# Layer 1's experts in products of 512 columns on two column groups

## The chip, the cores and the metric

One core of one Trainium2 chip runs the whole model in one launch. The metric is the device time of one launch in microseconds; the kernel before takes 1791.99 us (median of three runs, 1791.86 to 1792.71). Everything is computed in float32. The engines are TensorE (matrix products, PE in the profile, PEld for its weight loads), VectorE (DVE), ScalarE (ACT), GpSimd (POOL) and SyncE (SP), which issues nearly all of the DMAs.

## The reference, cut to what matters

Two layers work on a stream of 256 latent tokens and one of 256 context tokens, 1024 features each. A layer has a token mixer and then a mixture of 16 experts. An expert chooses its tokens: in each stream it takes the 32 tokens with the largest affinity. The last layer leaves the context out, so layer 0 has 64 chosen tokens per expert (32 of each stream) and layer 1 has 32.

```python
cap = EC_FACTOR * n // N_EXPERTS                      # 2 * 256 // 16 = 32
aff = jax.nn.softmax((h @ w_router).astype(jnp.float32), axis=-1)
g, idx = lax.top_k(jnp.swapaxes(aff, 1, 2), cap)
xs = h[bidx, idx]
hid = jax.nn.silu(jnp.einsum('becd,edf->becf', xs, w1)) * jnp.einsum('becd,edf->becf', xs, w3)
y = jnp.einsum('becf,efd->becd', hid, w2) * g[..., None].astype(h.dtype)
return jnp.zeros_like(h).at[bidx, idx].add(y)
```

Each expert has three weight matrices of 1024x1024 floats, 12 MB in all; the 16 experts of a layer are 192 MB.

## The kernel before, in words

**Products of the experts.** The chosen tokens are the stationary operand, the weights the moving one. A layer has M tokens per expert (64 in layer 0, 32 in layer 1). The 128 columns of TensorE's array are cut into NT = 128 / M column groups, and the 1024 output features into as many pieces of NW = 1024 / NT columns; group j computes piece j on the PSUM partitions from M * j on. So layer 0 has two groups with products of 512 columns, and layer 1 has four groups with products of 256 columns. A result lies folded: M * NT = 128 partitions, NW columns.

**Loads.** A matrix comes in four loads of 1 MB (256 rows of the contraction, two for each of 128 partitions). The list `EXPERT_LOADS` numbers the 192 loads of a layer in the order of use: for each step e the eight loads of w1 and w3 of expert e (`expert_in`, line 1722), then the four of w2 of expert e - 1 (`expert_out`, line 1752). TensorE takes them with `next_slot`, which waits until the load has landed, and raises the semaphore `used` behind the last product of each load.

**Places.** Loads go into a ring of 7 slots, and some into spare places, memory that the layer no longer needs. In layer 1 the spare places take the loads 2, 5, 8 and so on to 44, every third one, 15 in all; each is used once. The others go round the ring in order: a load into a ring slot is issued by SyncE (line 581) when `used` shows that the slot's load before it has been read. `issue_order` puts the first 7 ring loads and the 15 spare ones ahead of all others, so 22 loads can be under way before TensorE has read one.

**Order on TensorE in step e.** First the products with w1 of expert e; then `turn_units` of expert e - 1: the hidden units, folded, are transposed (helper at line 974) in blocks of 128 columns, two blocks in layer 1 and four in layer 0, and ScalarE copies them to memory (line 1811, a helper); then the products with w3 of expert e; then those with w2 of expert e - 1. ScalarE applies Silu to the first product (line 2152), VectorE multiplies it with the second (line 2729). VectorE copies the folded y of an expert in four pieces of 32 partitions to its rows of Yg (line 2745). Experts are handled in groups of four: while one group is multiplied, the tokens of the next are gathered by products with one-hot matrices (line 1654), its gates are turned, and the group before is scattered (line 1682). In layer 1 a gather comes after step 1's products with w2 and another in step 2 behind the turn.

**The end.** The last expert's y is copied by VectorE (line 2738) and ScalarE in pieces, two each, as soon as `y_parts` says that a column group is done; in the last load the products run group by group for that. Then come the last scatter (line 1702), the norm, the residual and the stores.

**Products for the clock.** `keep_warm` (lines 981 to 984) puts products of 256 columns, whose result is not used, into a free half of a PSUM bank. In layer 1 they stand behind three of four loads of the last two experts in both `expert_in` and `expert_out`.

## Time and profile before

| | |
|---|---|
| time, median of three runs | 1791.99 us (1791.86 to 1792.71) |
| span of the profiled execution, first to last instruction | 1789.8 us |
| TensorE busy | 1612.4 us, 90% |
| VectorE, ScalarE, GpSimd busy | 36%, 19%, 15% |
| moved by DMA | 530 MB, 295 GB/s of HBM traffic on average |
| mean granted clock of TensorE | 0.953 of 2.4 GHz |

The profile is of one execution of the kernel. Layer 0's experts run from about 557 to 1004 us, layer 1's from 1346 to 1780 us. A line of the page or of a view names an engine, the line of the program, the operation, what it writes and reads, the shape and the count; a busy TensorE is not one at its peak, since matmuls overlap. The DMA share is the mean busy share of the core's 16 DMA engines. The granted clock is 1.00 at 2.4 GHz and 0.50 at 1.2 GHz.

### The profile page before, as it was taken

The numbers are of one execution on the slowest core, as the hardware profiler recorded it, in microseconds if no ns is written. First come the engines' busy times: TensorE is split into PE (matmuls) and PEld (weight loads), VectorE is DVE, ScalarE is ACT, GpSimd is POOL, SyncE is SP. The second block draws the span as 40 slices with busy tenths as digits, with TensorE's granted clock in tenths as the row PEclk, the third lists the DMA queues.
The fourth block names the chain that finished last, engine by engine and source line by source line (L and its number), as shares of the span: only waits on it lengthen the run. The fifth ranks groups of instructions, "written<-read, shape, count | busy, mean of one in ns | idle before, by whom it ended". The sixth has DMA issues, their size and how long they took to land.

```text
span 1789.8 us, 23904 instructions
## 1 busy us (share of the span) xinstructions
PE 1612.4 (90%) x9908; PEld 949.4 (53%) x9908; DVE 640.9 (36%) x1203; ACT 345.1 (19%) x886; POOL 264.0 (15%) x295
## 2 busy tenths in 40 slices
PE   8999999999999999989889999999998667676776
PEld 4656577777785433324223587688975222232233
DVE  2865455677753213112020555363231110010101
ACT  3223445111132100100001422542220000000001
POOL 4202422344200000000120002235500000000000
PEclk9999999999999999999999999999999886686799
DMA  9525005254699999999999754233799999999997
GB/s 366 196 94 173 1 24 189 94 212 166 226 394 346 407 423 421 421 421 421 413 408 421 275 177 127 82 119 126 264 379 401 420 421 421 421 421 421 421 420 294
DMA packets 134899, 530.12 MB, mean 296 GB/s; under 512 B 10245, under 2 KB 72875, under 8 KB 80265
## 3 DMA queue, kind: packets, MB, share of 16 engines
q1 hardware_dynamic: 131916, 525.15, 74.3%
q0 software_dynamic: 2816, 3.45, 0.9%
q8 instruction: 79, 1.29, 0.3%
q14 instruction: 28, 0.22, 0.0%
q10 hardware_dynamic: 60, 0.02, 0.0%
HBM read 527.48 MB, written 1.09 MB: 295 GB/s over the span
## 4 chain that ended last, share of the span: by engine, by line
PE 66%; DMA 29%; DVE 3%; ACT 1%; issue 1%; DVEq 0%; SPq 0%; ACTq 0%
DMA ring<-in_w_e_dram 29%; PE ps L1441 13%; PE ps L1082 11%; PE ps L1722 11%; PE ps L1554 5%; PE ps L1752 4%; PE ps L1500 4%; PE ps L974 3%; PE ps L1654 2%; PE ps L1372 2%; PE ps L1157 2%; PE ps L1282 2%; PE ps L1682 1%; PE ps L1394 1%; PE ps L995 1%
## 5 line engine op out<-in xcount | busy, mean ns | idle before, releaser
L1722 PE MATMUL ps<-ring,arena 128*32 128x256 f32 (+1 forms) x2800 | 367.4, 507 | 81.2 <-DMA ring<-in_w_e_dram 79.3
L1722 PEld LDWEIGHTS ps<-ring,arena 128*32 128x32 f32 (+1 forms) x2800 | 121.7, 128 | 305.5 <-issue 156.3
L1752 PE MATMUL ps<-ring,arena 128*32 128x256 f32 (+1 forms) x1456 | 199.1, 529 | 68.6 <-DMA ring<-in_w_e_dram 68.4
L1752 PEld LDWEIGHTS ps<-ring,arena 128*32 128x32 f32 (+1 forms) x1456 | 64.4, 133 | 197.9 <-issue 96.8
L1811 ACT ACTIVATE arena<-ps 128x256 f32<-128x256 f32 (+4 forms) x227 | 97.3, 437 | 309.7 <-PE ps L1441 170.2
L2745 DVE COPY arena<-ps 32x512 f32<-32x512 f32 (+1 forms) x120 | 66.4, 554 | 252.8 <-PE ps L1752 251.6
L2729 DVE TENSOR_TENSOR arena<-arena,ps 128x512 f32<-128x512 f32 (+1 forms) x32 | 17.7, 555 | 370.8 <-PE ps L1722 370.8
L2152 ACT ACTIVATE arena<-ps 128x512 f32<-128x512 f32 (+1 forms) x32 | 15.7, 490 | 677.2 <-PE ps L1722 677.2
L1441 PE MATMUL ps<-arena,ring 128*128 128x128 f32 (+1 forms) x728 | 127.7, 321 | 0.0
L1082 PE MATMUL ps<-arena,ring 128*128 128x512 f32 (+1 forms) x352 | 120.4, 497 | 0.0
L1441 PEld LDWEIGHTS ps<-arena,ring 128*128 128x128 f32 x728 | 109.5, 191 | 19.3 <-issue 11.5
L2264 DVE SCALAR_TENSOR_TENSOR arena<-ring,cT,arena 128x2048 f32<-128x2048 f32 x42 | 105.8, 2558 | 0.6
L946 POOL TENSOR_TENSOR arena<-arena,vrow 128x128 f32<-128x128 f32 x24 | 10.0, 419 | 573.8 <-PE ps L974 473.4
L1082 PEld LDWEIGHTS ps<-arena,ring 128*128 128x128 f32 x352 | 65.7, 190 | 48.8 <-issue 44.8
L1500 PE MATMUL ps<-arena 128*128 128x512 f32 (+1 forms) x256 | 89.3, 487 | 1.9 <-DVE arena L2505 1.0
L1082 PE MATMUL ps<-ring,arena 128*128 128x256 f32 x384 | 85.2, 380 | 0.0
L1554 PE MATMUL ps<-ring,arena 128*128 128x256 f32 x384 | 83.9, 380 | 1.2 <-DVE arena L2551 1.2
L1554 PEld LDWEIGHTS ps<-ring,arena 128*128 128x128 f32 x384 | 72.6, 190 | 12.1 <-DVE arena L2551 2.4
L1082 PEld LDWEIGHTS ps<-ring,arena 128*128 128x128 f32 x384 | 72.1, 190 | 9.9 <-issue 0.5
L2517 DVE TENSOR_TENSOR arena<-ps,arena 128x256 f32<-128x256 f32 (+1 forms) x96 | 32.4, 353 | 89.0 <-PE ps L1441 87.0
L974 PEld LDWEIGHTS ps<-ident,arena 128*128 128x128 f32 (+1 forms) x356 | 44.6, 161 | 35.2 <-issue 29.5
L974 PE MATMUL ps<-ident,arena 128*128 128x128 f32 (+1 forms) x356 | 60.5, 292 | 1.8 <-DVE arena L2495 1.3
(302 smaller groups left out, 1913.5 us busy)
## 6 DMA issues: line engine op xcount, KB each, us to landing
ring<-in_w_e_dram SPq DMA_DIRECT2D x355, 1024.0 KB, 15.3
ring<-in_w_in_dram SPq DMA_DIRECT2D x42, 1024.0 KB, 9.7
ring<-in_w_mod_dram SPq DMA_DIRECT2D x32, 1024.0 KB, 7.4
arena<-in_w_e_dram SPq DMA_DIRECT2D x20, 1024.0 KB, 9.0
ring<-in_w_mod_dram SPq DMA_DIRECT2D x16, 512.0 KB, 10.5
ring<-in_w_out_dram SPq DMA_DIRECT2D x8, 1024.0 KB, 10.6
arena<-in_w_mod_dram SPq DMA_DIRECT2D x8, 1024.0 KB, 14.2
arena<-in_w_br_ml_dram SPq DMA_DIRECT2D x8, 512.0 KB, 5.6
```

The lines of the kernel that those rows point to most:

```text
L974: return pe.transpose(o, i, ident[0:n, 0:n])
L1082: mm = pe.matmul(o(ps[:, PROJECTION_BANK[i], :]), a, b, start=k == 0, stop=k == len(pairs) - 1)
L1157: mm = pe.matmul(ps[:, PROJECTION_BANK[pj_index(0, name)], :], first_w[k // 4][:, k % 4, j * P:(j + 1) * P], hT[:, k, :], start=k == 0, st ...
L1282: mm = pe.matmul(ps[:, 5 + o % 2, ti * 129:ti * 129 + 129], E[u % 2][:, s, t * P:(t + 1) * P], mv1[:, s, h, :], start=j == 0, stop=j == le ...
L1441: mm = pe.matmul(o, wt[:, k, :], at[:, k, :], start=name in first and k == 0, stop=k == 3, skip_group_check=True)
L1500: mm = pe.matmul(ps[:, branch_bank(u), tq], wb[:, k0 + k, cols], src[:, k, tq], start=k == 0, stop=k == nk_ - 1)
L1554: mm = pe.matmul(ps[:, o % 6, 0:BLK], merged[:, k, t * P:(t + 1) * P], wo[nb][:, k, :], start=k == 0, stop=k == KD - 1)
L1722: mm = pe.matmul(ps[M * j:M * j + M, m, 0:NW], XSTs[l][e // GROUP % 2][:, kk, e % GROUP, 0:M], w[:, k, j * NW:(j + 1) * NW], start=kk == 0 ...
L1752: mm = pe.matmul(ps[M * j:M * j + M, y_bank, 0:NW], hidTs[l][:, (kk % nb) * P + (kk // nb) * M:(kk % nb) * P + (kk // nb) * M + M], w[:, k ...
L1811: return act.activation(o, i, ACT.Copy)
L2264: ins = dve.scalar_tensor_tensor(out=acc[s], in0=w_slot(n), scalar=cT[:, k, s:s + 1], in1=acc[s], op0=ALU.mult, op1=ALU.add)
L2745: ins = dve.tensor_copy(Yg[ee * CAP:(ee + 1) * CAP, si, at:at + NW], ps[j * CAP:(j + 1) * CAP, 3, 0:NW])
```

## The change

In both layers NT is 2, so layer 1 multiplies in products of 512 columns on two column groups of 32 columns, and its folded results lie on R = 64 partitions with 512 columns. Silu, the product with it, the transposes (four blocks of 64 partitions instead of two of 128) and the copies of y (two pieces of 512 columns instead of four of 256) follow. In the last step VectorE copies the first half of y and ScalarE the second; the last scatter waits in layer 1 for the one and then for the other. The products of `keep_warm` are left out. The buffers of Silu, the hidden units, the one-hot rows and the gates get other places.

```diff
--- before.py
+++ after.py
@@ -81,7 +81,8 @@
         self.pairs = [(h, d) for h in range(HEADS) for d in range(2)]
 
         self.M = CAP * self.ns
-        self.NT = P // self.M
+        self.NT = 2
+        self.R = self.M * self.NT
         self.NW = D // self.NT
 
 
@@ -434,14 +435,15 @@
         G1 = view(18432, 2, D)
         junk_y = view(12288, D)
 
-        hots, Srs, Sgs = ([view(20480 + 512 * b, 2, 2, P), view(19200 + 256 * b, 1, 2, P)] for b in range(3))
+        hot_places = row[1][:, 0:256], row[1][:, 256:512], view(19712, 256)
+        hots, Srs, Sgs = ([view(20480 + 512 * b, 2, 2, P), hot_places[b].rearrange("p (s c n) -> p s c n", s=1, c=2)] for b in range(3))
         mod4_acc = [view(at, 512) for at in (13312, 13824, 21504, 22912)]
         XTs = [view(8192, 4, KD, P), view(6144, 4, KD, P)]
         XSTs = [[view(8192 + 2048 * b, KD, GROUP, 64) for b in range(2)],
                 [view(8192 + 1024 * b, KD, GROUP, 32) for b in range(2)]]
         Yg = view(12288, 2, D)
         Ya = view(14336, 4, D)
-        sghs, hids, hidTs = ([view(18432 + 512 * b, 512), view(18432 + 256 * b, 256)] for b in range(3))
+        sghs, hids, hidTs = ([view(18432 + 512 * b, 512), view(18432 + 512 * b, 256 if b == 2 else 512)] for b in range(3))
         G2s = [view(8192, 2, D), view(7168, 2, D)]
         junk2 = view(18432, D)
         diag = view(19456, 4, P)
@@ -1695,8 +1697,10 @@
                     for o in range(NB_):
                         si, c2, half = o // 4, (o // 2) % 2, o % 2
                         if o < 2:
-                            pe.wait_ge(sem("y_taken"), before("y_taken", l) + N_EXP + half)
-                            pe.wait_ge(sem("y_half"), 2 * l + half + 1)
+                            if l == 0 or half == 0:
+                                pe.wait_ge(sem("y_taken"), before("y_taken", l) + N_EXP + half)
+                            if l == 0 or half:
+                                pe.wait_ge(sem("y_half"), 2 * l + (1 if l else half + 1))
                         if o == 7:
                             sums_into_banks((7,))
                         pe.matmul(ps[:, final_bank(L, o), :], GTs[l][:, si, c2 * P:(c2 + 1) * P], Yg[:, si, half * 512:(half + 1) * 512],
@@ -1724,14 +1728,12 @@
                         mm.then_inc(used, 1)
                         if l == 0 and e == 0 and m == 0 and q == 0:
                             gather(0, gather_pieces(L, 0)[3:4])
-                        if l and e >= N_EXP - 2 and q < 3:
-                            keep_warm(2, m)
 
                 def turn_units(e):
 
                     pe.wait_ge(sem("hid_ready"), before("hid_ready", l) + e + 1)
                     for b in range(nb):
-                        mm = transpose(ps[:, 2, b * P:(b + 1) * P], hids[l][:, paired(b)], P)
+                        mm = transpose(ps[:, 2, b * L.R:(b + 1) * L.R], hids[l][0:L.R, paired(b)], L.R)
                     mm.then_inc(sem("hid_tr"), 1)
 
                 def expert_out(e):
@@ -1750,13 +1752,11 @@
                         for k, j in [(k, j) for j in range(NT) for k in range(2)] if last else [(k, j) for k in range(2) for j in range(NT)]:
                             kk = 2 * q + k
                             mm = pe.matmul(ps[M * j:M * j + M, y_bank, 0:NW],
-                                           hidTs[l][:, (kk % nb) * P + (kk // nb) * M:(kk % nb) * P + (kk // nb) * M + M],
+                                           hidTs[l][:, (kk % nb) * L.R + (kk // nb) * M:(kk % nb) * L.R + (kk // nb) * M + M],
                                            w[:, k, j * NW:(j + 1) * NW], start=kk == 0, stop=kk == KD - 1)
                             if last and k == 1 and j < NT - 1:
                                 mm.then_inc(sem("y_parts"), 1)
                         mm.then_inc(used, 1)
-                        if l and e >= N_EXP - 2 and q < 3:
-                            keep_warm(2 if e == N_EXP - 2 else 1, y_bank)
 
                 gather(0, gather_pieces(L, 0)[0:3])
                 for e in range(N_EXP + 1):
@@ -2149,13 +2149,13 @@
                         act.wait_ge(used, expert_load(l, e, 0, 3) + 1)
                         if e:
                             act.wait_ge(sem("hid_ready"), before("hid_ready", l) + e)
-                        act.activation(sghs[l][:, 0:NW], ps[:, 0, 0:NW], ACT.Silu).then_inc(sem("silu"), 1)
+                        act.activation(sghs[l][0:L.R, 0:NW], ps[0:L.R, 0, 0:NW], ACT.Silu).then_inc(sem("silu"), 1)
                     if e:
                         act.wait_ge(sem("hid_tr"), before("hid_tr", l) + e)
-                        copy(hidTs[l][:, 0:NW], ps[:, 2, 0:NW]).then_inc(sem("hidT_ready"), 1)
+                        copy(hidTs[l][:, 0:4 * L.R], ps[:, 2, 0:4 * L.R]).then_inc(sem("hidT_ready"), 1)
                     if e == N_EXP:
                         exp_ln()
-                        for j in (1, 3):
+                        for j in (1,) if l else (1, 3):
                             if j * CAP // L.M < L.NT - 1:
                                 act.wait_ge(sem("y_parts"), before("y_parts", l) + j * CAP // L.M + 1)
                             else:
@@ -2726,10 +2726,10 @@
                     if e < N_EXP:
                         dve.wait_ge(sem("silu"), before("silu", l) + e + 1)
                         dve.wait_ge(used, expert_load(l, e, 1, 3) + 1)
-                        dve.tensor_tensor(hids[l][:, 0:NW], sghs[l][:, 0:NW], ps[:, 1, 0:NW], ALU.mult)\
+                        dve.tensor_tensor(hids[l][0:L.R, 0:NW], sghs[l][0:L.R, 0:NW], ps[0:L.R, 1, 0:NW], ALU.mult)\
                             .then_inc(sem("hid_ready"), 1)
                     if e == N_EXP:
-                        for j in (0, 2):
+                        for j in (0,) if l else (0, 2):
                             if j * CAP // L.M < L.NT - 1:
                                 dve.wait_ge(sem("y_parts"), before("y_parts", l) + j * CAP // L.M + 1)
                             else:
@@ -2740,7 +2740,7 @@
                     elif e:
                         ee = (e - 1) % GROUP
                         dve.wait_ge(used, expert_load(l, e - 1, 2, 3) + 1)
-                        for j in range(4):
+                        for j in range(L.R // CAP):
                             si, at = y_piece(L, j)
                             ins = dve.tensor_copy(Yg[ee * CAP:(ee + 1) * CAP, si, at:at + NW],
                                                   ps[j * CAP:(j + 1) * CAP, 3, 0:NW])
```

## Rows read from the trace of the kernel before

**Rows 1.** Slices of the page: granted clock and DMA share in 40 equal slices, tenths.
```profile
PEclk9999999999999999999999999999999886686799
DMA  9525005254699999999999754233799999999997
```
**Rows 2.** The page's chain that ended last, by line, shares of the span.
```profile
DMA ring<-in_w_e_dram 29%; PE ps L1441 13%; PE ps L1082 11%; PE ps L1722 11%; PE ps L1554 5%; PE ps L1752 4%; PE ps L1500 4%; PE ps L974 3%; PE ps L1654 2%; PE ps L1372 2%; PE ps L1157 2%; PE ps L1282 2%; PE ps L1682 1%; PE ps L1394 1%; PE ps L995 1%
```
**Rows 3.** Timeline of SyncE's DMA issues, 1341 to 1350: start, length, issues.
```profile
1341.29 0.33 SPq L581 DMA_DIRECT2D arena<-in_w_e_dram  x1
1347.57 1.19 SPq L581 DMA_DIRECT2D ring<-in_w_e_dram  x2
```
**Rows 4.** Stretches at layer 1's start: busy times, then clock, DMA share, GB/s.
```profile
1347.00:1348.00 1.00, 1.00 (x28) 0.57 (x24) 1.00 (x4) 0.00 (x0) 0.00 (x0) 1.00 0.20 82
...
1349.00:1350.00 1.00, 1.00 (x28) 0.60 (x20) 0.00 (x0) 0.00 (x0) 0.00 (x0) 1.00 0.67 279
1350.00:1354.00 4.00, 4.00 (x80) 2.39 (x76) 0.31 (x1) 0.39 (x1) 0.00 (x0) 1.00 1.01 424
```
**Rows 5.** The same view at layer 1's end.
```profile
1770.00:1771.00 1.00, 0.39 (x8) 0.34 (x12) 0.97 (x3) 0.98 (x2) 0.00 (x0) 1.00 1.00 418
1771.00:1772.00 1.00, 1.00 (x17) 0.45 (x6) 0.11 (x1) 0.47 (x1) 0.00 (x0) 1.00 0.71 295
...
1777.00:1778.00 1.00, 0.21 (x5) 0.08 (x8) 0.00 (x0) 0.00 (x0) 0.00 (x0) 1.00 0.04 16
```
**Rows 6.** Timeline of TensorE in layer 1: start, length, line, operation, shapes, count.
```profile
1346.44 1.93 PE L1722 MATMUL ps<-ring,arena 128*32 128x256 f32 x32
1348.19 1.05 PE L1722 MATMUL ps<-X,arena 128*32 128x256 f32 x16
...
1369.59 2.15 PE L1654 MATMUL ps<-arena,X 128*128 128x128 f32 x16
1371.67 1.07 PE L1722 MATMUL ps<-arena 128*32 128x256 f32 x16
```
**Rows 7.** The same view in layer 0.
```profile
907.79 0.60 PE L1722 MATMUL ps<-ring,arena 128*64 128x512 f32 x2
908.90 7.03 PE L1682 MATMUL ps<-arena 128*128 128x512 f32 x16
...
915.87 7.09 PE L1722 MATMUL ps<-ring,arena 128*64 128x512 f32 x32
922.78 3.60 PE L1752 MATMUL ps<-ring,arena 128*64 128x512 f32 x16
926.88 1.94 PE L1752 MATMUL ps<-ring,arena 128*64 128x512 f32 x8 [0.49 <-DMA ring<-in_w_e_dram]
```
**Rows 8.** DMA queues and issues: 1350 to 1790 (two rows), then 560 to 1000.
```profile
q8 instruction: 26, 0.43, 0.4%
ring<-in_w_e_dram SPq DMA_DIRECT2D x168, 1024.0 KB, 16.0
...
q8 instruction: 15, 0.25, 0.2%
```
**Rows 9.** Timeline of the last loads: layer 1 (first three), then layer 0.
```profile
1760.66 1.94 PE L1752 MATMUL ps<-ring,arena 128*32 128x256 f32 x16 [1.34 <-DMA ring<-in_w_e_dram]
...
1777.92 1.09 PE L1752 MATMUL ps<-ring,arena 128*32 128x256 f32 x16 [0.79 <-DMA ring<-in_w_e_dram]
...
1779.59 3.67 PE L1702 MATMUL ps<-arena,cT 128*128 128x512 f32 x8 [0.57 <-ACT arena L1811]
...
1001.25 1.41 DVE L2738 COPY arena<-ps 32x512 f32<-32x512 f32 x2 [7.46 <-PE ps L1752]
1001.99 1.98 PE L1702 MATMUL ps<-arena 128*128 128x512 f32 x4 [0.72 <-DVE arena L2738]
```
**Rows 10.** Stretches bound by DMA: layer 0's start, layer 0, layer 1.
```profile
560.00:600.00 40.00, 40.00 (x200) 15.73 (x201) 7.65 (x18) 2.95 (x7) 0.00 (x0) 1.00 0.96 381
...
920.00:960.00 40.00, 35.54 (x150) 10.78 (x148) 4.11 (x6) 3.58 (x6) 0.00 (x0) 1.00 1.01 422
...
1500.00:1550.00 50.00, 32.71 (x327) 11.64 (x323) 3.52 (x10) 1.81 (x5) 0.80 (x2) 0.70 1.01 421
```

## The prediction

> **What bounds the kernel now.** I read the slices of the page first, then the chain of waits, then the stretches in which layer 1's experts begin and end. The slices show the DMA near full from about 1340 us on, while the granted clock of TensorE, which has less to do, drops below full [rows 1]. The chain agrees: 29% of the whole span is waiting for expert weights [rows 2]. So in layer 1 a product that gets slower costs nothing by itself. It costs something in three places: where its lateness empties the DMA queue, where the change alters what else the DMA engines carry, and after the last weights have landed.
>
> The first place is the start. At 1346.44 us TensorE begins on weights in 22 places (7 of the ring, 15 spare). The last of these was issued at 1341.29, and the next transfer only at 1347.57, when the first ring slot has been read [rows 3, 6]. In between the DMA runs dry: its share is 0.20 from 1347 to 1348, and 1.01 from 1350 on [rows 4]. The last place is the end. The share is 1.00 until 1771, 0.71 in the next microsecond, 0.04 from 1777 [rows 5], and the last load's products start at 1777.92 [rows 9]. So some DMA engines are done about 6.5 us before the slowest. That ramp is part of the time.
>
> **The change, term by term.**
>
> *One load (1 MB of weights).* Now it is 16 matmuls of 256 columns on four column groups; two loads without a wait take from 1346.44 to 1348.19, 0.87 us each [rows 6]. After the change it is 8 matmuls of 512 columns on two groups: as many columns, half as many at a time, twice as long. Layer 0 already runs this form, with 64 instead of 32 units per group: four loads take from 915.87 to 922.78, 1.728 us each [rows 7]. Both are at the full 2.4 GHz.
>
> *The DMA queue runs dry.* Of the first 45 loads every third lies in a spare place, and reading it frees no ring slot: three loads read give two new transfers. A transfer takes 2.48 us: 170 of them (192 loads less 22; two issued before 1350, 168 after [rows 3, 8]) from about 1349.5 to 1771.4 [rows 4, 5]. So TensorE must read three loads in 4.96 us, 1.65 each, to keep the DMA full. With 0.87 it does; with 1.728 and the work in between it does not. The last transfer that it holds up is the one into the slot of load 45, the first behind the spare ones; from there on each load read frees a slot. When has it read load 45? 46 loads at 1.728 are 79.5 us. Between them lie three turns of the hidden units, four transposes each: a turn of four lasts in layer 0 from 907.79 + 0.43 (the last pair of the load before) to 908.90 [rows 7], with 0.1 to go back 0.75 us, so 2.25 for three; two gathers of rows, each 1371.67 - 1369.59 = 2.08 [rows 6], 4.16; and one turn of gates, two transposes, taken as half a turn, 0.4. Together 86.3, so 1432.7. A transfer is issued 0.27 after a load's products end (1347.57 - 1346.44 - 0.87), and bytes flow 1.9 us later (1347.57 to 1349.5) [rows 3, 4]: 1434.9. This transfer and those behind it are 140 of the 170, 347.5 us, so the engines that are done first end at 1782.4 instead of 1771.4: **+11.0 us**. Bounds: with the work between the loads wholly hidden it would be 6.8 less, +4.2, but layer 0 hides none of it, so I take the full sum, with 1.1 us below it and 1.5 above for turns and gathers.
>
> *The ramp at the end.* No row names what sets the engines apart. The candidate is the instruction queue: from 1350 to 1790 it makes 26 loads of some 16 KB beside the weights; layer 0's experts, with half as many matmuls per load, need 15 in an equal 440 us [rows 8]. If these loads delay single engines, 26 of them made 6.5 us. After the change the engines are level again whenever the DMA runs dry, so the count begins at about 1434; 350 us at one load in 29 us make 12, and 12/26 of 6.5 is 3.0: **-3.5 us**. Bounds: 0, if the loads have nothing to do with it; -5.9, if no engine is hit twice.
>
> By the Trainium skill, page "Runtime: NRT & Kernel Launch", section "Instruction fetch mechanics", a sequencer fetches its program in 16 KiB blocks through a DMA queue of its own, at a cost that is mostly hidden. The block size agrees with the rows (0.43 MB in 26 loads [rows 8]); by "hidden" the ramp would stay and the sum be 3.5 us higher, which is rival A.
>
> *The tail.* Now the last load starts at 1777.92 and the last scatter at 1779.59, 1.67 us later: 1.09 of products, 0.58 until the scatter [rows 9]. After the change the products last 1.94, as those of a layer 0 load that waited [rows 7], and the scatter starts 0.74 after them, since it waits for a copy of 32x512, as in layer 0 from 1001.25 to 1001.99 [rows 9]: 2.68. **+1.0 us.** From the scatter to the stores the work is the same. At the low clock the load would cost 1.7 more and the scatter's four pairs of matmuls 0.43 each, so up to +4.4.
>
> *Edits at nothing.* Silu and the product with it work on twice the columns and half the partitions; they have the four loads of the next phase, 6.9 us, before the transposes need them, and the y copies, two of 32x512 at 0.7 [rows 9] instead of four of 32x256, have eight. The products that were put beside the last two experts' loads lie in waits: behind the last of them TensorE still waited 0.79 for its weights [rows 9]. The new places in memory bring no wait.
>
> *Sum.* 11.0 - 3.5 + 1.0 = +8.5 us. The profiled execution spans 1789.8; the median of the runs, 1791.99, lies 2.2 above it, which I take as constant. Span 1798.3, **time 1800.5 us**.
>
> **The clock.** Bound by DMA, layer 1 runs today at a mean granted clock of 0.70 between 1500 and 1550; layer 0, as much bound by DMA and with the longer products, at 1.00 [rows 10]. At the low level, 1.2 GHz, a load's products take 1.94 instead of 1.09 [rows 9]. After the change TensorE works 1.73 of each 2.48 us, as in layer 0, so I expect the full clock. What differs from layer 0 is that a matmul uses 32 columns of the array and not 64, and no row shows a stretch of such pairs.
>
> By the Trainium skill, page "TensorE: Matmul & The Clock Gate", section "HAM oscillation — how this bites in real kernels", a kernel whose bursts of products are shorter than its waits for weights falls to the low clock at each of them. Layer 0's rows show no such fall at waits of this size; if the rule held here, rival B would come.
>
> **Rivals.**
> *A, the ramp stays*, because instruction loads don't make it, or strike the same engine: 1791.99 + 11.0 + 1.0 = 1804.0. For it: no row ties the two together. Against: nothing but weights and instructions moves in that stretch [rows 8]. Chance 0.14.
> *B, the clock falls*, or the two groups don't run side by side, which has the same price: a load takes 3.46 us, more than its transfer, and TensorE sets the pace. From load 52 on, at about 1445, 140 loads are 484 us, turns, gathers and scatters at half speed some 45, the tail 15: about 1990. For it: the low clock in today's layer 1. Against: layer 0. Chance 0.08.
> *C, not slower.* TensorE keeps the DMA fed after all. The point is 1.65 us per load with all work included: at or under it the first term shrinks to the 0.87 by which the first slot comes free later, and the ramp's gain covers that and the tail: 0.9 + 1.0 - 3.5 gives 1790.4, with the ramp's whole 5.9 it is 1788.0. For it: 1.728 is close to 1.65. Against: turns and gathers come on top, and at layer 0's own start, with the same pace, the share is 0.96 [rows 10]. Chance 0.06.
>
> **Numbers.** My forecast has 0.72, A 0.14, B 0.08, C 0.06. A measurement of this kernel tells about 0.2%, 3.6 us, from no change. Slower: forecast, A and B but for their lower edge, 0.93; the same: most of C and that edge, 0.05; faster: 0.02. Range: 9.9 - 5.9 + 0.9 = +4.9 at the low end, 1796.8; 12.5 + 0 + 1.0 and a microsecond of the tail's clock at the high end, 1806.5. It holds A and leaves out B and C.
>
> **What would show it.** Right: expert loads issued 1.7 and 3.4 us apart between 1348 and 1433; a DMA share under 0.97 there, lowest beside the two gathers, and 1.01 after; clock 1.00 to the end; 12 or so instruction loads after 1434 and a ramp of about 3 us; the last load's products at about 1785.4 and the scatter 2.7 us later. Wrong: a share of 1.01 from 1350 on (C), a clock under 0.9 after 1440 (B), a ramp over 5 us (A).

## The result, and the profile after

The changed kernel takes **1802.02 us** (median of 4 runs, 1801.31 to 1804.19) against 1791.92 for the kernel before, run beside it (1790.64 to 1792.71): a ratio of 1.0061 with a 95% interval of [1.0049, 1.0072]. It is 10.1 us slower. Its profiled execution took 1801.31 us with a span of 1799.5, 9.7 more than the span before. The predicted time was 1800.5, in a range from 1796.8 to 1806.5.

Slices of the page (granted clock, then DMA share, in 40 slices) and the chain that ended last, as in [rows 1, 2]:

```profile
PEclk9999999999999999999999999999999999999999
DMA  9525014355699999999999565135699999999997
...
DMA ring<-in_w_e_dram 23%; PE ps L1726 15%; PE ps L1443 13%; PE ps L1084 11%; PE ps L1754 6%; PE ps L1556 5%; PE ps L1502 4%; PE ps L976 3%; PE ps L1656 2%; PE ps L1684 2%; PE ps L1374 2%; PE ps L1159 2%; PE ps L1284 2%; PE ps L1396 1%; PE ps L997 1%
```

The clock is at its upper level to the end, where it was at 6 to 8 tenths before. Waiting for expert weights has gone from 29% of the chain to 23%, and the first expert products (now L1726, before L1722) from 11% to 15%: TensorE has more to do in the chain, and the kernel is slower.

TensorE's timeline at layer 1's start (start, length, line, operation, shapes, count), as in [rows 6], and SyncE's issues, as in [rows 3]:

```profile
1345.64 3.63 PE L1726 MATMUL ps<-ring,arena 128*32 128x512 f32 x16
1349.10 1.89 PE L1726 MATMUL ps<-X,arena 128*32 128x512 f32 x8
1350.81 3.60 PE L1726 MATMUL ps<-ring,arena 128*32 128x512 f32 x16
...
1364.55 1.89 PE L1726 MATMUL ps<-arena 128*32 128x512 f32 x8
1366.37 0.69 PE L976 MATMUL ps<-ident,arena 64*128 64x64 f32 x4
1366.98 3.63 PE L1726 MATMUL ps<-ring,arena 128*32 128x512 f32 x16
...
1380.84 2.15 PE L1656 MATMUL ps<-shared,X 128*128 128x128 f32 x16
1382.92 1.91 PE L1726 MATMUL ps<-arena 128*32 128x512 f32 x8
```
```profile
1347.59 0.33 SPq L583 DMA_DIRECT2D ring<-in_w_e_dram  x1
1349.31 0.33 SPq L583 DMA_DIRECT2D ring<-in_w_e_dram  x1
...
1426.58 0.33 SPq L583 DMA_DIRECT2D ring<-in_w_e_dram  x1
1428.29 0.33 SPq L583 DMA_DIRECT2D ring<-in_w_e_dram  x1
1431.73 0.33 SPq L583 DMA_DIRECT2D ring<-in_w_e_dram  x1
```

A load takes 1.71 to 1.73 us (1349.10 to 1350.81, 1345.64 to 1349.10 for two), a gather 2.08 (1380.84 to 1382.92), a turn of the units 0.71 (1366.27, where the load of 1364.55 is done, to 1366.98). Each ring load that is read brings one issue, 1.72 apart; where a spare load lies between, 3.44 (1428.29 to 1431.73). The issue at 1431.73 is that behind load 45.

Stretches (busy times of PE, PEld, DVE, ACT, POOL, then clock, DMA share, GB/s) at the start and at the end, as in [rows 4, 5], and the queue of TensorE's instruction loads from 1434 to 1800, as in [rows 8]:

```profile
1347.00:1348.00 1.00, 1.00 (x8) 0.30 (x6) 0.52 (x3) 0.00 (x0) 0.00 (x0) 1.00 0.06 25
1350.00:1354.00 4.00, 4.00 (x22) 1.12 (x20) 0.00 (x0) 0.59 (x1) 0.00 (x0) 1.00 1.00 360
1385.00:1395.00 10.00, 10.00 (x56) 4.41 (x54) 1.37 (x4) 0.98 (x2) 0.00 (x0) 1.00 0.79 289
1430.00:1440.00 10.00, 10.00 (x50) 2.92 (x48) 0.20 (x2) 0.97 (x2) 0.00 (x0) 1.00 1.01 419
...
1781.00:1782.00 1.00, 0.93 (x6) 0.14 (x4) 0.00 (x0) 0.00 (x0) 0.00 (x0) 1.00 1.00 418
1782.00:1783.00 1.00, 1.00 (x7) 0.23 (x4) 0.00 (x0) 0.00 (x0) 0.00 (x0) 1.00 0.83 336
1784.00:1785.00 1.00, 0.88 (x4) 0.26 (x6) 0.00 (x0) 0.00 (x0) 0.00 (x0) 1.00 0.20 82
...
q8 instruction: 11, 0.18, 0.2%
```

From 1350 to 1430 TensorE is busy without a gap and the DMA is not, though the share hides it: at 1.00 it moves 360 GB/s in one stretch, at 1.01 it moves 419 in another. GB/s is the better column here. At the end the share leaves 1.00 at 1782 instead of 1771.

The last load, as in [rows 9]:

```profile
1786.58 1.92 PE L1754 MATMUL ps<-ring,arena 128*32 128x512 f32 x8 [0.54 <-DMA ring<-in_w_e_dram]
...
1788.52 0.68 DVE L2738 COPY arena<-ps 32x512 f32<-32x512 f32 x1 [8.49 <-PE ps L1754]
...
1789.26 3.70 PE L1706 MATMUL ps<-arena,cT 128*128 128x512 f32 x8 [0.76 <-DVE arena L2738]
```

Sixteen landing records, one of each DMA engine, end each transfer. By those of the last transfer, the engine that is done first ends at 1782.41 (before 1771.51) and the slowest at 1786.54 (before 1777.88). So the 9.7 us of the span are +10.9 until the first engine is done, -2.2 of the ramp (4.13 instead of 6.37), and +1.0 from the last load's start to the scatter (2.68 instead of 1.67); the wait behind the last landing is 0.04 in both.

### The profile page after: what moved, and what is told of

Read it like the earlier page. It is cut to its first block, busy times and chain, and to the rows that moved or that the text cites. A ratio compares the mean times of both kernels' runs of the same rounds, so it can differ in the third digit from the quotient of the medians.

```text
span 1799.5 us, 20730 instructions
## 1 busy us (share of the span) xinstructions
PE 1693.6 (94%) x8338; PEld 921.2 (51%) x8338; DVE 640.2 (36%) x1172; ACT 348.4 (19%) x885; POOL 264.2 (15%) x295
## 3 DMA queue, kind: packets, MB, share of 16 engines
HBM read 527.48 MB, written 1.09 MB: 294 GB/s over the span
## 4 chain that ended last, share of the span: by engine, by line
PE 72%; DMA 23%; DVE 3%; ACT 1%; issue 1%; DVEq 0%; SPq 0%; ACTq 0%
DMA ring<-in_w_e_dram 23%; PE ps L1726 15%; PE ps L1443 13%; PE ps L1084 11%; PE ps L1754 6%; PE ps L1556 5%; PE ps L1502 4%; PE ps L976 3%; PE ps L1656 2%; PE ps L1684 2%; PE ps L1374 2%; PE ps L1159 2%; PE ps L1284 2%; PE ps L1396 1%; PE ps L997 1%
## 5 line engine op out<-in xcount | busy, mean ns | idle before, releaser
L1726 PE MATMUL ps<-ring,arena 128*64 128x512 f32 (+1 forms) x1872 | 431.6, 598 | 41.3 <-DMA ring<-in_w_e_dram 39.7
L1726 PEld LDWEIGHTS ps<-ring,arena 128*64 128x64 f32 (+1 forms) x1872 | 112.5, 123 | 333.8 <-issue 231.1
L1754 PE MATMUL ps<-ring,arena 128*32 128x512 f32 (+1 forms) x968 | 225.7, 597 | 36.9 <-DMA ring<-in_w_e_dram 35.9
L2729 DVE TENSOR_TENSOR arena<-arena,ps 128x512 f32<-128x512 f32 (+1 forms) x32 | 21.9, 683 | 391.3 <-PE ps L1726 391.3
L1754 PEld LDWEIGHTS ps<-ring,arena 128*32 128x32 f32 (+1 forms) x968 | 57.7, 123 | 198.5 <-issue 116.8
L2745 DVE COPY arena<-ps 32x512 f32<-32x512 f32 x90 | 61.7, 685 | 238.8 <-PE ps L1754 238.0
L976 PEld LDWEIGHTS ps<-ident,arena 128*128 128x128 f32 (+2 forms) x388 | 48.3, 165 | 39.6 <-issue 33.4
L976 PE MATMUL ps<-ident,arena 128*128 128x128 f32 (+2 forms) x388 | 62.5, 284 | 1.8 <-DVE arena L2495 1.3
L1856 ACT ACTIVATE arena<-ps 128x256 f32<-128x256 f32 (+3 forms) x68 | 30.0, 452 | 166.4 <-PE ps L1084 158.9
## 6 DMA issues: line engine op xcount, KB each, us to landing
ring<-in_w_out_dram SPq DMA_DIRECT2D x8, 1024.0 KB, 10.7
```

The costliest lines, as they stand in the source:

```text
L976: return pe.transpose(o, i, ident[0:n, 0:n])
L1726: mm = pe.matmul(ps[M * j:M * j + M, m, 0:NW], XSTs[l][e // GROUP % 2][:, kk, e % GROUP, 0:M], w[:, k, j * NW:(j + 1) * NW], start=kk == 0 ...
L1754: mm = pe.matmul(ps[M * j:M * j + M, y_bank, 0:NW], hidTs[l][:, (kk % nb) * L.R + (kk // nb) * M:(kk % nb) * L.R + (kk // nb) * M + M], w[ ...
L2745: ins = dve.tensor_copy(Yg[ee * CAP:(ee + 1) * CAP, si, at:at + NW], ps[j * CAP:(j + 1) * CAP, 3, 0:NW])
```

## The experiments

The theory to be tested: while spare loads lie between ring loads, TensorE's pace sets how fast ring places come free, and at 1.73 us a load it is too slow; the ramp is made by instruction loads; the tail is the longer last load. The rivals: the longer products cost something all along; the ramp has another cause; the products of no use that the change drops were worth something.

The kernels' times, beside what the landing records give. "Start" is TensorE's first expert load in layer 1; it moves by over 2 us between the profiled executions, so the first engine's end is counted from it. "q8 loads" are TensorE's instruction loads in that stretch.

```
kernel                       spare places at  start    first engine done  ramp   q8 loads  median us
                                              us       us after start     us     1350-1790
before                       every third      1346.44  425.07              6.37  26        1791.1 to 1791.9
changed                      every third      1345.64  436.77              4.13  14        1802.02
e1 changed, spread           every sixth      1346.50  426.33              3.34  14        1791.28
e2 before, spread            every sixth      1345.32  424.97              6.60  26        1791.80
e3 before, no warm products  every third      1346.90  425.19              6.37  25        1793.63
e4 changed, no-effect ops    every third      1346.80  437.08              3.78  14        1802.55
e6 first four experts on 4   every third      1346.18  425.38              4.87  17        1791.20
e7 last expert out on 4      every third      1345.80  436.74              3.80  14        1802.01
e9 changed                   every fourth     1347.70  429.69              3.22  14        1794.50
e10 changed                  every second     1345.68  446.29              3.62  13        1810.78
e5 changed, 2970 writes      every third      1347.73  442.23             10.71  13        1814.47
e11 changed, 990 writes      every third      1346.83  436.69              6.53  14        1804.33
e8 spread, ends on 4         every sixth      1345.93  425.51              3.45  14        1790.65
e12 e8 with warm products    every sixth      1346.42  425.09              3.75  15        1788.80
```

### The spare places, wider apart

```diff
-         {2: "ctx_rows", 5: "mixer_consts", 8: "old_rows", 11: "ya0", 14: "mix0", 17: "yg", 20: "mix1", 23: "mix2",
-          26: "mix3", 29: "merged_end", 32: "ya1", 35: "gains", 38: "held", 41: "params", 44: "xst1"}]
+         {5: "ya0", 11: "ya1", 17: "yg", 23: "ctx_rows", 29: "mixer_consts", 35: "old_rows", 41: "mix0", 47: "mix1",
+          53: "mix2", 59: "mix3", 65: "merged_end", 71: "gains", 77: "held", 83: "params", 89: "xst1"}]
```

(SPARE_ORDER names the same places in the same order by their new loads.)

> The changed kernel, with its 15 spare places on every sixth of the first 90 expert loads (from load 5) instead of every third of the first 45; nothing else differs. Theory (the DMA runs dry because three loads read free two places): with six loads read freeing five, TensorE needs about 1.89 us a load with its turns and gathers, 2.27 us per freed place, less than the 2.48 of a transfer. Then the dry stretch from 1350 to 1430 goes (over 415 GB/s from 1355 on), only the first place that comes free 0.87 later is left, the engine that is done first ends at about 1772.3 instead of 1782.35, and the time falls by some 10 us, to 1791 to 1793. Rival (the loss sits in the longer products, turns or copies themselves): 1801 to 1803, with the transfers ending where they did. Ramp: instruction loads now count from 1350 and not from 1434, so 4 to 5 us instead of 4.1.

Measured: 1791.28 us, ratio to before 1.0000 [0.9991, 1.0009]. Its stretches:

```profile
1354.00:1375.00 21.00, 21.00 (x100) 5.92 (x98) 0.68 (x1) 1.76 (x5) 0.00 (x0) 1.00 1.01 422
1390.00:1410.00 20.00, 20.00 (x102) 7.09 (x100) 3.41 (x7) 0.98 (x2) 0.00 (x0) 1.00 1.01 422
...
1772.00:1773.00 1.00, 1.00 (x6) 0.12 (x2) 0.00 (x0) 0.00 (x0) 0.00 (x0) 1.00 0.77 311
```

TensorE is as busy as in the changed kernel, 21.00 of 21, with the same products; only the order of the places differs, and the DMA is at 422 GB/s all along. 10.7 us are gone. Between the first place that comes free and the last load, the products' length costs nothing by itself. The ramp came out at 3.34, where 4 to 5 was expected.

The control is the same edit in the kernel before.

> Control: the same spread of the spare places in the kernel before, whose loads take 0.87 us. Theory: three loads read take 2.6 us and free two places, and the DMA wants two in 4.96, so it was never dry behind the first refill and the spread gives nothing: 1791.9 within 1 us. Rival (the new places or the new order of the early transfers are worth something by themselves): faster by 2 us or more here too, and what the spread gives the changed kernel isn't the dry queue alone.

Measured: 1791.80, ratio 1.0001 [0.9992, 1.0010]. The spread itself is worth nothing where TensorE keeps up.

### How far apart: every fourth, every second

```diff
+         {2: "ctx_rows", 6: "ya0", 10: "mixer_consts", 14: "yg", 18: "old_rows", 22: "mix0", 26: "mix1", 30: "ya1",
+          34: "mix2", 38: "mix3", 42: "merged_end", 46: "gains", 50: "held", 54: "params", 58: "xst1"}]
```
```diff
+         {1: "ctx_rows", 3: "mixer_consts", 5: "old_rows", 7: "ya0", 9: "mix0", 11: "yg", 13: "mix1", 15: "mix2",
+          17: "mix3", 19: "merged_end", 21: "ya1", 23: "gains", 25: "held", 27: "params", 29: "xst1"}]
```

> The changed kernel with its 15 spare places on every fourth of the first 60 loads. The prediction's sum for the first term, done again: the last transfer held up is that into the place of load 59, the first behind the spare ones; 60 loads at 1.728 with 4 turns, 2 gathers and a turn of gates are 111 us, so its bytes flow at 1459.8, and it and those behind it are 126 of the 170: 312.5 us, end 1772.3 on the engine done first, 10 less than with every third. Theory: 1792 to 1794.5 (some of it for places that come late beside the gathers). Rival (what counts is that spare places are read at all while TensorE is slow, not how many in a row of loads): about 1798, half way between every third and every sixth.

> The changed kernel with its 15 spare places on every second of the first 30 loads: two loads read free one place. The same sum: the first load behind the spare ones is load 30; 31 loads at 1.728 with 2 turns and 2 gathers are 59.2 us, bytes from 1407.8; that transfer and those behind it are 155 of the 170, 384.4 us: end 1792.2 on the engine done first, 9.8 more than with every third. Theory: 1811 to 1813. Rival (the dry stretch is shorter, so it costs less): 1802 or under.

Measured: 1794.50 (ratio 1.0021 [1.0012, 1.0030]), at the upper edge of what was expected, and 1810.78 (1.0113 [1.0097, 1.0128]), 0.2 us under it. Stretches of the second, then of the first:

```profile
1375.00:1408.00 33.00, 33.00 (x168) 11.88 (x166) 6.13 (x13) 0.98 (x2) 0.00 (x0) 1.00 0.73 259
1408.00:1430.00 22.00, 21.61 (x103) 6.13 (x100) 2.30 (x6) 1.34 (x3) 2.56 (x3) 1.00 1.01 419
```
```profile
1390.00:1410.00 20.00, 20.00 (x102) 7.09 (x100) 3.39 (x7) 0.98 (x2) 0.00 (x0) 1.00 0.96 381
1410.00:1430.00 20.00, 20.00 (x96) 5.79 (x94) 0.70 (x2) 1.35 (x3) 2.57 (x3) 1.00 1.01 424
```

With every second place the dry stretch is shorter, ends at 1408 as worked out, and costs more, because the DMA is emptier in it (259 GB/s). The first engine is done 446.3 us after the start, where the sum gave 1792.2 - 1346.4 = 445.8. With every fourth the sum gave 425.9 and 429.7 was measured: here it went wrong, and that the time still lies in its range is luck. The row shows why: from 1410 on the DMA is full, long before load 59 is read, so the last transfer held up is not the one behind the last spare load. Worked out anew for load 27, behind the second gather: 28 loads at 1.728, two turns and two gathers are 54.0, with 2.2 until bytes flow; 150 transfers are left, 372 us; together 428.2, which leaves 1.5 open. The sum has to be made for each load, and the latest one counts.

### The first four experts on four column groups

```diff
+    def shape(self, e, four):
+
+        NT = 4 if self.n and e in four else 2
+        return NT, D // NT, self.M * NT, D // NT // P
...
+IN4, OUT4 = (0, 1, 2, 3), (0, 1, 2, 3)
```

(Each product, activation and copy of an expert takes its sizes from this; the weights lie as they did.)

> The changed kernel with layer 1's experts 0 to 3 (loads 0 to 51) back on four column groups with products of 256 columns, and experts 4 to 15 on two as the change has them; the spare places stay at every third load. Theory: TensorE's pace costs only while three loads read free two places, that is up to load 45; so the dry stretch goes (over 415 GB/s from 1350 on), the engine done first ends near 1772 instead of 1782, the ramp is the shorter one of 3.3 to 4.2 us and the tail keeps its 1.0: 1790.5 to 1791.8. Rival (the longer products cost something all along the stretch): 12 of 16 experts keep them, so 1797 or more.

Measured: 1791.20, ratio 0.9998 [0.9989, 1.0006]. Loads 52 to 191 keep the long products, and the first engine is done 425.4 us after the start, 0.3 later than before. That takes the same 11 us away by the other of the two factors, TensorE's pace, and bears out that, for the queue, only the first loads matter. The ramp, expected at 3.3 to 4.2, was 4.87.

### The dropped products, alone

```diff
-                        if l and e >= N_EXP - 2 and q < 3:
-                            keep_warm(2, m)
...
-                        if l and e >= N_EXP - 2 and q < 3:
-                            keep_warm(2 if e == N_EXP - 2 else 1, y_bank)
```

> One part of the change alone: the kernel before without the products of no use beside the loads of the last two experts; four column groups stay. Theory: they hold the clock up at the end only because TensorE, with 0.87 of 2.48 us to do, would fall to 1.2 GHz there; without them the last load's products take 1.94 instead of 1.09 and the last scatter's products are up to twice as long, so the time is 1 to 2.6 us longer (1793 to 1794.5), with the clock below 0.8 behind 1750. Rival (they were in waits and do nothing): 1791.9 within 0.7 us.

Measured: 1793.63, ratio 1.0011 [1.0002, 1.0019], 2.2 us slower than the kernel before beside it. TensorE's last loads:

```profile
1773.58 1.93 PE L1750 MATMUL ps<-ring,arena 128*32 128x256 f32 x16 [1.17 <-DMA ring<-in_w_e_dram]
1776.05 1.50 PE L1750 MATMUL ps<-ring,arena 128*32 128x256 f32 x16 [0.54 <-DMA ring<-in_w_e_dram]
1778.50 1.09 PE L1750 MATMUL ps<-ring,arena 128*32 128x256 f32 x16 [0.95 <-DMA ring<-in_w_e_dram]
```

A load at the lower level (1.2 GHz) takes 1.93, at the upper 1.09; in this execution the last one happened to find the upper level, and its span of 1790.4 is only 0.6 over the 1789.8 of the kernel before. In others it may not have: that the 2.2 us are the low clock in the last loads is likely, and not shown. In the kernel before these products earn their place. In the changed kernel, with 1.92 us of work in each load and waits of 0.54, the clock stays up without them: the change pays for their loss itself.

By the Trainium skill, page "TensorE: Matmul & The Clock Gate", section "HAM oscillation — how this bites in real kernels", bursts shorter than the waits between them start cold each time. The rows above agree in part: of three loads that begin some 2.5 us apart, one takes 1.93, one 1.50 and the last 1.09. In the changed kernel the last load's 1.92 us are longer than its wait of 0.54, and its clock shows no fall.

### The tail on four column groups

```diff
+IN4, OUT4 = (), (15,)
```

The last expert's second products take the old form, and y is copied in four pieces.

> The changed kernel with the last expert's second products (its last four loads) back on four column groups, y copied in four pieces as before; all else as the change has it. Theory: this takes back the tail's term alone: last load's products 1.09 instead of 1.92 and 0.58 instead of 0.76 to the scatter, 1.0 us less: 1801.0. Rival: with so little to do in the last four loads TensorE falls to 1.2 GHz, the last load's products take up to 1.94 and nothing or less is won: 1802 to 1803.

Measured: 1802.01 (1799.77 to 1803.21), ratio 1.0057 [1.0044, 1.0069].

```profile
1781.46 1.89 PE L1763 MATMUL ps<-ring,arena 128*32 128x256 f32 x16 [0.89 <-DMA ring<-in_w_e_dram]
1783.93 1.56 PE L1763 MATMUL ps<-ring,arena 128*32 128x256 f32 x16 [0.58 <-DMA ring<-in_w_e_dram]
1786.38 1.09 PE L1763 MATMUL ps<-ring,arena 128*32 128x256 f32 x16 [0.89 <-DMA ring<-in_w_e_dram]
1788.05 3.67 PE L1711 MATMUL ps<-arena,cT 128*128 128x512 f32 x8 [0.57 <-ACT arena L1820]
```

In the profiled execution the tail is back at 1.67 (1786.38 to 1788.05), so the term's size is right. But two of the last four loads, at 1.89 and 1.56, ran at the lower level in whole or in part, and the median is no better than the changed kernel's. That the other executions met the low clock in their last load is likely, and e12 below speaks for it; no profile of them was taken.

### Instruction loads and the ramp

A first try (e4) put 2970 instructions without any effect on GpSimd, in 27 batches:

```diff
+                                for _ in range(110):
+                                    pool.nop()
```

> The changed kernel with 2970 instructions of no effect on the otherwise idle GpSimd, in batches of 110 beside experts 5 to 15, so that its sequencer makes about 11 or 12 more instruction loads of 16 KB in the DMA-bound stretch; TensorE's program is the same. Theory (instruction loads set the DMA engines apart, so that the slowest ends later): the ramp grows from 4.1 us to about 6 or 7, the time by 2 to 3 us, to 1804 to 1805; the engine that is done first ends where it did. Rival A of the prediction (the ramp has nothing to do with instruction loads): ramp 4.1 as it was, 1802 within 0.7 us.

Measured: 1802.55, ramp 3.78. It decides nothing: the page counts 20743 instructions, 13 more than the changed kernel, and GpSimd's queue has the same 27 instruction loads. Such instructions did not make GpSimd's program longer. So they were replaced by writes that do:

```diff
+                    if l and g:
+                        for e in range(4 * g + 1, 4 * g + 4):
+                            for a in ((e, 0, 3), (e, 1, 3), (e - 1, 2, 3)):
+                                pool.wait_ge(used, expert_load(l, *a) + 1)
+                                for i in range(109):
+                                    pool.memset(filler[0:1, i:i + 1], 0.0)
+                                own(pool.memset(filler[0:1, 109:110], 0.0))
```

> The changed kernel, whose otherwise idle GpSimd writes 2970 times one element of a place that nobody reads, in 27 batches beside experts 5 to 15; instructions without effect had not made its program longer, these do. In the traces so far GpSimd's 27 instruction loads carry 0.22 MB, 8 KB each; 2970 instructions of 64 B would be some 23 more of them behind 1465 us. Theory (instruction loads set the DMA engines apart, whichever engine's they are): the ramp at the end grows from 4.1 us to 5.5 to 7, the engine that is done first stays, and the time rises by 1.5 to 3 us, to 1803.5 to 1805. Rival A of the prediction (the ramp has nothing to do with instruction loads, or small ones are hidden): ramp 4.1 within 0.5, 1802 within 0.7 us.

Measured: 1814.47 (1813.04 to 1815.43), **12.4 us** more than the changed kernel. GpSimd's instruction queue from 1434 to 1800, and the stretches at the end:

```profile
q14 instruction: 26, 0.21, 0.1%
```
```profile
1790.00:1791.00 1.00, 0.80 (x4) 0.26 (x6) 0.00 (x0) 0.00 (x0) 0.00 (x0) 1.00 0.26 107
1791.00:1792.00 1.00, 1.00 (x6) 0.12 (x2) 0.00 (x0) 0.00 (x0) 0.00 (x0) 1.00 0.06 25
1796.00:1800.00 4.00, 2.94 (x14) 0.49 (x10) 0.00 (x0) 0.00 (x0) 0.00 (x0) 1.00 0.06 25
```

A share of 0.06 is one engine of sixteen. From 1791 to 1800 a single DMA engine is still moving its sixteenth of the weights while the others are done. The landing records show how it got there: the slowest engine lies 2.2 us behind the first in a transfer issued at 1473, and then 2.9, 3.6, 4.2, 4.9, 5.6, 6.2, 6.9, 7.5, 8.2, 8.9, 9.5, 10.2 and 10.9 by 1660: 13 steps of 0.66 for 14 instruction loads; the other fifteen stay within 2.4. So GpSimd's instruction loads go through one DMA engine, each putting it back by 0.66 us. From some 10 us on the others stand too, as no place is read before its slowest part has landed: the first engine is done 5.5 us later than in the changed kernel, counted from the start (442.23 against 436.77).

The writes themselves are not what delays the engine. The batches of writes that start at 1511.94 and 1625.88 us fall between two instruction loads (1507.5 and 1525.5, 1621.4 and 1639.5), and the distance stays at 3.6 and at 8.2 beside them.

The theory had the direction and not the size: 1.5 to 3 us were expected. A third of the writes tells whether it is the instruction loads at all:

```diff
+                        for e in range(4 * g + 1, 4 * g + 2):
```

> The changed kernel with a third of GpSimd's writes: 990, beside experts 5, 9 and 13, some 8 instruction loads of 8 KB. In the run with 2970 the trace had 24 more of them and one DMA engine alone came to land 10.7 us behind, about 0.65 more with each, up to some 10.5, where the others began to stand too. Theory (all of GpSimd's instruction loads go through one DMA engine, each putting its weights 0.65 back): that engine falls 5.2 us further back; the ramp becomes 5 to 8 us, with one engine alone behind, and the time 1803 to 1806. Rival (the 12 us came from elsewhere, such as GpSimd's weights being late): the ramp stays 4 and the time goes by a third of the 12, or not at all.

Measured: 1804.33, 2.3 more than the changed kernel; ramp 6.53. Its queue from 1434 to 1800, and a stretch of its end:

```profile
q14 instruction: 10, 0.08, 0.1%
```
```profile
1787.00:1788.00 1.00, 0.46 (x4) 0.14 (x4) 0.00 (x0) 0.00 (x0) 0.00 (x0) 1.00 0.06 25
```

Eight more loads at 0.66 are 5.3: the slowest engine is 6.53 behind the first, 2.5 behind the next. The first engine's end is untouched (436.69). An instruction load does delay a DMA engine, and the kernel ends with its slowest engine.

By the Trainium skill, page "Runtime: NRT & Kernel Launch", section "Instruction fetch mechanics", a sequencer fetches through a DMA queue of its own, and the cost of a block is mostly hidden. For the engine that fetches, the rows agree (from 1440 to 1790 the changed kernel's TensorE waits 49.6 us for weights and 2.5 for everything else); for the weights beside it they do not, as 0.66 us of one DMA engine each time is not hidden in a stretch bound by DMA.

No run changed TensorE's own instruction loads alone. With 25 or 26 of them the ramp was 6.4 to 6.6 in three kernels, with 17 it was 4.9, with 13 to 15, and GpSimd left alone, it was 3.2 to 4.1 in eight. The landing records of the kernel before show the step itself. Add up how far each of the sixteen engines lies behind the first: the sum is 3.4 us in the transfer issued at 1347.57 and 46.7 in the last one, and it rises in steps, nearly all of 1.4 to 1.9 us, one with each of the 26 instruction loads, with little change between them. That is 1.7 us a load on average, with GpSimd's two loads counted in, and on one engine each time.

The number of loads alone does not set the ramp. In the last transfer of the kernel before, eight engines lie within 1.3 us of the first and the other eight 4.6 to 6.4 behind it. At some 1.55 us a load that would be six engines put back three times and two four times, 26 together (an estimate from these distances). In the kernel with spread places (e1), 14 loads leave none more than 3.3 behind. The ramp is what the engine with the most loads has lost; what chooses the engine was not found out.

### A version that beats both

Spread places, first expert's first products on four groups (IN4 = (0,)), last expert's second ones too (OUT4 = (15,)).

> A version meant to beat both: the changed kernel with the spare places spread over every sixth load, the first expert's first products on four column groups (so that the first place comes free 0.86 us earlier) and the last expert's second products on four (tail). Theory: 1791.3 of the spread alone, less 0.9 at the start, less 1.0 at the end: 1789.4, some 2 us under the kernel before, which is about what can be told. Rival: the first refill is not what the transfers wait for at the start, or the clock falls at the end: 1790.5 to 1792.

Measured: 1790.65 (1788.64 to 1792.89), ratio 0.9997 [0.9988, 1.0006]: not told from before. In its profiled execution two of the last loads took 1.94 and 1.54. With products of no use beside them:

```diff
+                        if l and e == N_EXP - 1 and q < 3:
+                            keep_warm(2, y_bank)
```

> The version with spread places and both ends on four column groups, with two products of no use beside each of the last four loads but the last, as the kernel before had them. Theory: without them the clock fell in these loads (1.94 and 1.54 us for two of them), so that some executions end with the last load at the low clock; with them the last load takes 1.09 in all, and the time is 1789 to 1790, with a narrower spread than 1788.6 to 1792.9. Rival (the spread comes from ahead of layer 1's experts, where the first load started anywhere between 1345.3 and 1347.7): 1790.7 and the same spread.

Measured: **1788.80** (1787.78 to 1790.38), ratio 0.9988 [0.9979, 0.9996]: 2.3 us under the kernel before, 13 under the changed one.

```profile
1772.84 1.07 PE L1763 MATMUL ps<-ring,arena 128*32 128x256 f32 x16 [0.24 <-DMA ring<-in_w_e_dram]
...
1775.30 1.09 PE L1763 MATMUL ps<-ring,arena 128*32 128x256 f32 x16 [0.33 <-DMA ring<-in_w_e_dram]
1776.96 3.67 PE L1711 MATMUL ps<-arena,cT 128*128 128x512 f32 x8 [0.57 <-ACT arena L1822]
```

Each load is at the upper level, the tail is 1.66, and the spread of the times is 2.6 us instead of 4.3. What it wins over the kernel before is the ramp, 3.75 for 6.37.

## Why the prediction came out as it did

**The DMA queue runs dry: the mechanism right, the size 0.8 us short.** From the start of TensorE's first load to the end of the first engine, 436.0 us were worked out (1782.4 - 1346.44) and 436.77 measured, against 425.07 before. That the first engine still ended at 1782.41, just as forecast, is luck: the experts began 0.8 us earlier in this execution. The issue behind load 45 was put at 1433.0 for a start at 1346.44, so at 1432.2 for this execution's 1345.64; it came at 1431.73, so what is missing lies behind that issue. Places and pace are both needed: spreading the places (e1) takes all but 1.3 us of the 11.7 away, of which 0.86 are the first place that comes free later, quickening the first loads (e6) all but 0.3, and crowding the places (e10) makes it 21.2. The sum went by the last spare load; that was so here and with every second, not with every fourth.

**The ramp: the step that failed.** It was to shrink by 3.5 us, from 6.5 to 3.0; it shrank by 2.2, to 4.13. The number of instruction loads was as foretold, 11 behind 1434 for "12 or so", and that they put single engines back is shown above. What was wrong is that the engines be level when the dry stretch ends: by the landing records they lie 1.6 and 1.4 us apart in the transfers issued at 1428.29 and 1431.73. From there the ramp grew by 2.7, to 4.13; 3.0 was worked out. Only behind the gap beside the second gather, in the transfer issued at 1394.57, were they nearly level, 0.45 apart; what set them apart again by 1428, with one instruction load between, stays open. The share 12/26 itself was a rough rule, as the ramp goes by the engine that is put back most often and not by the count. The span came out 1.2 us longer than forecast (1799.5 for 1798.3); this term alone is 1.3 of it, and the dry queue, 10.9 for 11.0, gives 0.1 back. Rival A, a ramp that stays, at 1804.0, was wrong too: the ramp shrank, and its premise that instruction loads don't make it does not hold.

**The tail: right**, +1.0 (2.68 for 1.67), the last load 1.92 long and the scatter 0.76 behind it, for 1.94 and 0.74.

**Edits at nothing: right for this kernel, for a reason the text gave only half.** The dropped products lie in waits, but without them the kernel before loses 2.2 us (e3), likely to the clock. They could go here because the clock stays up without them beside the longer products.

**The clock: right**, 1.00 to the end; rival B did not come. The rule of bursts shorter than their waits, which the prediction sets beside it, does not bear on this kernel: a load's products last 1.73 us, and TensorE's 87 waits for weights from 1440 to 1790 are 0.57 us on average and 1.6 at most. Pairs of 32 columns of the array do run side by side: 1.71 to 1.73 us a load, as in layer 0. **Rival C** failed on its own condition, 1.65 us a load with all work included: the first 46 loads took 1.87 each (1345.64 to 1431.5, just ahead of the issue at 1431.73).

**The signs to look for:** the spacing of the issues, the clock, the instruction loads and the 2.7 us to the scatter were met. Three were not: the ramp of about 3 us was 4.13, the last load's products came at 1786.58 instead of 1785.4, and the share was to lie under 0.97 in the dry stretch and was 1.00 from 1350 to 1354 while only 360 GB/s were moved.

## What to carry to other kernels

Where a ring of buffers is helped out by extra places that are used once, look at what frees them: reading an extra place gives no new transfer, so each stretch of the order needs (reads per freed place) x (time per read, with all work between) under the time of a transfer, and the load at which this is furthest behind sets the loss. An engine that "only waits for the DMA" on average can be made slower for nothing in one stretch and at full price in another. At the end of a stretch bound by DMA, the kernel ends with its slowest DMA engine; instruction loads, even of an idle engine, make it slower, the more so the more of them fall on the same DMA engine.

## What the runs showed that was not expected

- GpSimd's instruction loads (8 KB each) went through one DMA engine and put it back 0.66 us each; 24 more of them cost 12.4 us of the kernel's time, though they are 0.2 MB beside the 178 MB that the changed kernel moves from 1350 to 1790.
- TensorE's instruction loads (16 KB each) put one DMA engine back by some 1.5 us each. In the kernel before, eight of the sixteen engines took nearly all of that delay.
- The DMA share can read 1.00 at 360 GB/s, where 421 is what a full stretch moves.
- TensorE's first expert load in layer 1 started anywhere from 1345.3 to 1347.7 us in these executions; what moves it lies ahead of the change, and was not looked for.
